# Attention's inverse row sums: spread through device memory, output scaling of a pair moved into the next pair

## What was changed

For all pairs but the last of each attention, the inverse row sums are no longer widened and transposed. SyncE stores them to a tensor in device memory (`inv_d`) and loads them back, broadcast to 64 partitions per head. `rowinv` has two copies. VectorE does `scaled_gate` and `output` of pair i - 1 in the iteration of pair i, after six of the eight logit blocks of pair i + 1, and ScalarE and GpSimd make the two parts of that output later in the iteration. One semaphore (`inv_moved`) counts stores and loads in turn. The last pair keeps the old way. SyncE's program puts each store and load between the mask rows of the first attention, and behind the first weight load of the second group of the output product in the second attention. A semaphore pair (`f_ps`, `f_read`) becomes one, to make room.

```diff
@@ -141,6 +141,7 @@
             return nc.alloc_sbuf_tensor_at(name, shape, dt, offset=at)
 
         K = 1024
+        inv_d = nc.dram_tensor("inv_d", (NH // 2 + AH // 2, 2, T), F32, kind="Internal").ap()
 
         ring_at = cursor[0]
         raw = place("raw", [P, RING, KU, COLS])
...
@@ -193,7 +194,7 @@
         spacer = place("spacer", [P, 8])
         negmax = place("negmax", [P, 2, NB])
         rowsum = place("rowsum", [P, 2, NB])
-        rowinv = place("rowinv", [P, 2, NB])
+        rowinv = place("rowinv", [P, 2, 2, NB])
         sel = place("sel", [MH, MH, P])
         ph = cursor[0]
         room = 229344 - ph
...
@@ -585,6 +588,21 @@
                     last = pool.tensor_tensor(diag, diag, tri[:], ALU.add)
                 last.then_inc(a["mb_ready"], 1)
 
+        def store_inverses(sp, a, i):
+
+            if a["moved0"] + i:
+                sp.wait_ge(inv_moved, 32 * (a["moved0"] + i))
+            sp.wait_ge(a["sum_read"], 2 * i + 2)
+            with nc.allow_non_contiguous_dma(reason="a column per head and token block"):
+                sp.dma_start(inv_d[a["moved0"] + i].rearrange("e (b p) -> p e b", p=P), rowinv[:, i % 2]).then_inc(inv_moved, 16)
+
+        def load_inverses(sp, a, i):
+
+            sp.wait_ge(inv_moved, 32 * (a["moved0"] + i) + 16)
+            if i:
+                sp.wait_ge(a["scaled_ready"], i)
+            sp.dma_start(a["wide"][:], inv_d[a["moved0"] + i].unsqueeze(1).broadcast_to([2, 64, T])).then_inc(inv_moved, 16)
+
         def dsa_rows_sp(sp, a, source):
 
             for i in range(a["pairs"]):
@@ -634,24 +652,26 @@
             def widen(i):
 
                 act.wait_ge(a["sum_read"], 2 * i + 2)
-                act.activation(a["wide"][:].rearrange("p b (e d) -> p b e d", e=2),
-                               rowinv[:].rearrange("p e b -> p b e").unsqueeze(3).broadcast_to([P, NB, 2, 64]), ACT.Copy).then_inc(a["pt_act"], 1)
+                act.wait_ge(a["scaled_ready"], i)
+                act.activation(a["wide"][:].rearrange("p (b e d) -> p b e d", e=2, b=NB),
+                               rowinv[:, i % 2].rearrange("p e b -> p b e").unsqueeze(3).broadcast_to([P, NB, 2, 64]), ACT.Copy).then_inc(a["pt_act"], 1)
 
             if a is dx:
                 exps(0, a["first_order"])
             for i in range(a["pairs"]):
                 more = i + 1 < a["pairs"]
                 copy(i, 0)
-                if i:
-                    high(i - 1)
                 if more:
                     exps(i + 1, a["order"][0])
                 copy(i, 1)
-                widen(i)
+                if not more:
+                    widen(i)
                 beside(i)
                 if more:
                     exps(i + 1, a["order"][1])
                     exps(i + 1, a["order"][2])
+                if i:
+                    high(i - 1)
             high(a["pairs"] - 1)
 
         def warm_products(pe, dst, n=WARM):
@@ -696,9 +716,9 @@
                         pe.wait_ge(a["pt_dve"], 3 * i + n // 2)
                 elif n == 1:
                     if i:
-                        pe.wait_ge(a["scaled_ready"], i)
+                        pe.wait_ge(a["pt_act"], 2 * i)
                 else:
-                    pe.wait_ge(a["pt_act"], 3 * i + 1)
+                    pe.wait_ge(a["pt_act"], 2 * i + 1)
                 for e, s in T_PARTS[n]:
                     for b in range(s, NB):
                         last = pe.transpose(out[:, c:c + P], buffer_of(a["p"], i)[e][:, OFF[b] + s * P:OFF[b] + (s + 1) * P], ident[:])
@@ -707,13 +727,14 @@
 
             def spread_sums(i):
 
-                pe.wait_ge(a["pt_act"], 3 * i + 3)
+                pe.wait_ge(a["pt_act"], 2 * i + 3)
                 for b in range(NB):
-                    last = pe.transpose(aux[:, 1, b * P:(b + 1) * P], a["wide"][:, b, :], ident[:])
+                    last = pe.transpose(aux[:, 1, b * P:(b + 1) * P], a["wide"][:, b * P:(b + 1) * P], ident[:])
                 last.then_inc(a["r_ps"], 1)
 
             def values(i):
                 pe.wait_ge(a["pt_dve"], 3 * i + 2)
+                pe.wait_ge(a["pt_act"], 2 * i + 2)
                 if i:
                     pe.wait_ge(t_ready, CH[a["chunk"]] + i)
                 for s in (0, 1, 3, 2):
@@ -750,7 +771,8 @@
                 else:
                     fill(1)
                 transposes(i, 4)
-                spread_sums(i)
+                if not more:
+                    spread_sums(i)
                 values(i)
 
         def attention_dve(dve, a, beside=lambda i: None):
@@ -769,7 +791,7 @@
             def copy(i, e):
                 dve.wait_ge(a["t_ps"], 5 * i + 2 * e + 1)
                 dve.tensor_copy(a["pT"][:, e, 0:T], aux[:, 0, :]).then_inc(a["pt_dve"], 1)
-                dve.reciprocal(rowinv[:, e, :], rowsum[:, e, :]).then_inc(a["sum_read"], 1)
+                dve.reciprocal(rowinv[:, i % 2, e, :], rowsum[:, e, :]).then_inc(a["sum_read"], 1)
 
             def copy_both(i):
                 dve.wait_ge(a["t_ps"], 5 * i + 5)
@@ -777,8 +799,15 @@
 
             def scaled_gate(i):
 
-                dve.wait_ge(a["r_ps"], i + 1)
-                dve.tensor_tensor(a["scaled"][:], aux[:, 1, :], a["gate"][:, i, :], ALU.mult).then_inc(a["scaled_ready"], 1)
+                if i:
+                    dve.wait_ge(t_ready, CH[a["chunk"]] + i)
+                if i + 1 < a["pairs"]:
+                    dve.wait_ge(inv_moved, 32 * (a["moved0"] + i + 1))
+                    src = a["wide"][:]
+                else:
+                    dve.wait_ge(a["r_ps"], 1)
+                    src = aux[:, 1, :]
+                dve.tensor_tensor(a["scaled"][:], src, a["gate"][:, i, :], ALU.mult).then_inc(a["scaled_ready"], 1)
 
             def output(i):
 
@@ -791,19 +820,20 @@
             soft(0, a["first_order"])
             for i in range(a["pairs"]):
                 more = i + 1 < a["pairs"]
-                if i:
-                    output(i - 1)
                 copy(i, 0)
                 if more:
                     soft(i + 1, a["order"][0])
                 copy(i, 1)
                 if more:
                     soft(i + 1, a["order"][1])
+                if i:
+                    scaled_gate(i - 1)
+                    output(i - 1)
                 copy_both(i)
-                scaled_gate(i)
                 if more:
                     soft(i + 1, a["order"][2])
                 beside(i)
+            scaled_gate(a["pairs"] - 1)
             output(a["pairs"] - 1)
 
         def free_tmp_of(eng, c):
...
@@ -948,7 +978,11 @@
                 if x == 2:
                     fox_rows_sp(sp, fx, (2,))
                 load_unit(sp, S["fox_out"], src_of["fox_out"], 0, 0, x)
-            fox_rows_sp(sp, fx, range(3, fx["pairs"]))
+            for i in range(fx["pairs"] - 1):
+                store_inverses(sp, fx, i)
+                if i + 3 < fx["pairs"]:
+                    fox_rows_sp(sp, fx, (i + 3,))
+                load_inverses(sp, fx, i)
             load_stage(sp, "fox_out", skip=1)
             load_stage(sp, "gu1")
 
@@ -979,7 +1013,13 @@
                 return [(slice(r, r + REL_COPIES), bass.AP(io["rel_u"].tensor, h * P * UROW + P - 1 - r, [[UROW - 1, REL_COPIES], [1, T]]))
                         for r in range(0, P, REL_COPIES)]
             dsa_rows_sp(sp, dx, shifted_rows)
-            load_stage(sp, "mix_out", skip=1)
+            for x in range(len(S["mix_out"].units[1])):
+                if x == 1:
+                    for i in range(dx["pairs"] - 1):
+                        store_inverses(sp, dx, i)
+                        load_inverses(sp, dx, i)
+                load_unit(sp, S["mix_out"], src_of["mix_out"], 0, 1, x)
+            load_stage(sp, "mix_out", skip=2)
             sp.wait_ge(dx["lg_ready"], 4 * AH)
             sp.dma_start(p_in[:], io["p_2"][0, 0].rearrange("(b p) d -> p b d", p=P)).then_inc(p_landed, 16)
             sp.wait_ge(x_ready, 16)
@@ -1532,12 +1572,12 @@
             lead(pool, "gate", split_lo, first_masks, None, unroll=True)
             fox_masks(pool, fx, 1)
             for i in range(fx["pairs"]):
-                if i:
-                    lo_chunks("og", 1, og_hi, og_lo, i - 1)
                 if i + 2 < fx["pairs"]:
                     fox_masks(pool, fx, i + 2)
                 if i < 4:
                     split_lo(pool, S["fox_out"], 0, 0, slice(i, i + 1))
+                if i:
+                    lo_chunks("og", 1, og_hi, og_lo, i - 1)
             lo_chunks("og", 1, og_hi, og_lo, DC - 1)
             output_stage(2, "fox_out", "gu1", "h3", 4)
             lead(pool, "gu1", split_lo, gu_epilogue, "down1", started=True)
```

More of the change, by code:

```diff
@@ L233, in build_program @@
             "pT": place("fox_pT", [P, 2, 1280], at=h_at + 20 * K), "scaled": place("fox_scaled", [P, T], at=h_at + 30 * K),
-            "wide": place("fox_wide", [P, NB, P], at=ph + 94 * K),
+            "wide": place("fox_wide", [P, T], at=ph + 94 * K),
             "gate": gate,
```

(20 more changed lines are left out.)

## What the kernel has to compute

```python
def fox_attention(q, k, v, dcum):          # 16 heads
    logits = einsum('bhqd,bhkd->bhqk', qi, k) * scale
    logits = logits + di[..., :, None] - dcum[..., None, :]
    logits = where(kpos <= qpos, logits, -inf)
    p = softmax(logits)
    return einsum('bhqk,bhkd->bhqd', p, v)
# fox_mixer: y = (o * sigmoid(gate)) @ w_o
# dsa_attention, 8 heads: logits of the selected keys plus a bias by distance, softmax, values
# second_block: ha = dsa_attention(...) * silu(a_z), then the product with w_out
```

## Where the time went without the edit

| what | us |
|---|---|
| three runs, median (lowest to highest) | 1935.28 (1933.6 to 1939.02) |
| span of the profiled execution | 1933.0 |
| TensorE busy | 1894.0 |
| VectorE busy | 783.2 |
| ScalarE busy | 733.7 |
| GpSimd busy | 958.5 |

### One profiled run, no edit

One profiled execution on the slowest core, in us unless ns is written; L12 is line 12 of the kernel. 1 busy time (PEld: TensorE's weight loads), 2 busy tenths in 40 slices (PEclk: granted clock), 3 DMA queues, 4 the chain that ended last, 5 costly groups with the idle time before them and its releaser, 6 DMA issues. The chain is left out here.

```text
span 1933.0 us, 27045 instructions
## 1 busy us (share of the span) xinstructions
PE 1894.0 (98%) x10410; PEld 1589.7 (82%) x10410; DVE 783.2 (41%) x1390; ACT 733.7 (38%) x1201; POOL 958.5 (50%) x550
## 2 busy tenths in 40 slices
PE   7999999999999999999999999999999999999998
PEld 4998888888888878988578888888786988776998
DVE  5666543543344235544735010110227770127213
ACT  4324324422222255455846222222344323347335
POOL 1435653555545435575634555554443443547652
PEclk9999999999999999999999999999999999999999
DMA  9555543656656323225513333323232334321232
GB/s 350 161 169 162 174 156 96 185 179 198 189 175 213 126 86 89 77 88 150 157 54 88 98 98 98 97 88 98 85 82 76 91 102 97 91 75 39 66 103 95
DMA packets 223718, 236.98 MB, mean 123 GB/s; under 512 B 16288, under 2 KB 184008, under 8 KB 223352
## 3 DMA queue, kind: packets, MB, share of 16 engines
q1 hardware_dynamic: 218784, 219.57, 37.6%
q10 hardware_dynamic: 4824, 15.88, 2.5%
HBM read 232.63 MB, written 2.79 MB: 122 GB/s over the span
## 5 line engine op out<-in xcount | busy, mean ns | idle before, releaser
L859 POOL TENSOR_TENSOR w_lo<-raw,w_hi 128x1024 fp32r<-128x1024 f32 (+1 forms) x296 | 718.4, 2441 | 498.8 <-ACT w_hi L852 483.3
L1594 PE MATMUL acc<-hh,w_hi 128*128 128x512 f32 (+1 forms) x1472 | 552.7, 375 | 6.4 <-POOL w_lo L859 3.7
L1594 PE MATMUL acc<-hh,w_lo 128*128 128x512 f32 (+1 forms) x1472 | 546.0, 371 | 0.0
L1594 PE MATMUL acc<-hl,w_hi 128*128 128x512 f32 (+1 forms) x1472 | 545.8, 371 | 0.0
L852 ACT ACTIVATE w_hi<-raw 128x1024 fp32r<-128x1024 f32 (+1 forms) x292 | 304.4, 1052 | 406.9 <-DMA raw<-in_ffn_w_down 158.1
L1594 PEld LDWEIGHTS acc<-hh,w_hi 128*128 128x128 f32 x1472 | 277.3, 188 | 63.6 <-issue 14.8
L1594 PEld LDWEIGHTS acc<-hh,w_lo 128*128 128x128 f32 x1472 | 277.3, 188 | 48.0
L1594 PEld LDWEIGHTS acc<-hl,w_hi 128*128 128x128 f32 x1472 | 277.5, 189 | 46.1 <-issue 0.2
L2186 DVE SCALAR_TENSOR_TENSOR ada_wide<-ada_raw,c_act,ada_wide 128x1024 f32<-128x1024 f32 x84 | 153.8, 1832 | 148.3 <-DMA ada_raw<-in_ada_w 117.8
L1594 PE MATMUL acc<-w_hi,hh 128*128 128x256 f32 x672 | 191.8, 285 | 0.0
L1594 PE MATMUL acc<-w_hi,hl 128*128 128x256 f32 x672 | 190.2, 283 | 0.0
(11 more groups left out here) (561 smaller groups left out, 2840.3 us busy)
## 6 DMA issues: line engine op xcount, KB each, us to landing
raw<-in_ffn_w_gu SPq DMA_DIRECT2D x176, 256.0 KB, 3.2
raw<-in_w_in SPq DMA_DIRECT2D x52, 512.0 KB, 3.6
ada_raw<-in_ada_w SPq DMA_DIRECT2D x50, 512.0 KB, 6.2
raw<-in_ffn_w_down SPq DMA_DIRECT2D x44, 512.0 KB, 3.6
raw<-in_a_w_in SPq DMA_DIRECT2D x32, 512.0 KB, 3.8
ada_raw<-in_ada_w ACTq DMA_DIRECT2D x30, 512.0 KB, 5.7
raw<-in_a_w_out SPq DMA_DIRECT2D x16, 512.0 KB, 3.6
ada_raw<-in_kv_ada_w SPq DMA_DIRECT2D x16, 512.0 KB, 5.4
```

The costliest lines, as they stand in the source:

```text
L859: eng.tensor_tensor(w_lo[:, s, part, :], raw[:, s, part, :], w_hi[:, s, part, :].bitcast(F32), ALU.subtract).then_inc(w_split, 1)
L1594: ins = pe.matmul(out, w, x, start=first and n == 0, stop=last and n == len(pairs) - 1, skip_group_check=check)
```

## Timing with the edit

The kernel now needs 7.0% more time.

The kernel after takes 2070.35 us (median of 4 runs, 2069.53 to 2072.36) against 1936.75 before (median of 4): ratio 1.0701, 95% interval 1.0683 to 1.0718. That is 134 us slower, five times the 27 us that were forecast.

What follows compares the result with a forecast made beforehand. The prediction took the first attention to be paced by mask rows, about 9 us a pair, rising to 13 us rounds: 5 x 4 + 6 = 26, carried as 1935 + 27 = 1962 us, range 1943 to 1982.

Steps and rivals of the forecast that it cites:

- That the mask rows, more than TensorE, set the first attention's pace: Sixteen-head attention: GpSimd waits for each pair's broadcast mask rows, which come 9 to 9.6 us behind those before.
- That the removed transposes and widenings are worth little: Ten of twelve pairs: at most about 6 us gained, mostly hidden by the mask rows in the first attention.
- That the load queues behind the rows, and that this makes a chain: SyncE's queue, first attention: load i lands behind pair i+3's rows; store i+1 and the next rows wait for it.
- The sum's round of 1 us to issue, 10 for rows and 2 for the load, 13 in all: First attention: 13 us a round against about 9, so rounds 1 to 5 lose 4 us each.
- may add some: The store's 4-byte pieces: a possible extra cost, given no size in the sum.
- The load at 2 us: Load of the inverses in each round with mask rows: estimated at 2 us of the 13.
- That loads with no rows in front, and the second attention, cost nothing: Loads 5 and 6 add no loss; the eight-head attention's 3 pairs gain under 2 us, less a late first load.
- 6 us more for the first round: First attention: the first of rounds 1 to 5 loses some 6 us beyond its 4.
- That the moved output scaling is free: VectorE's later output scaling in both attentions: the forecast gave it no term and no size.
- The rival, not slower if the small loads land in 2 to 4 us,: Loads do not queue behind rows; 0.6 us per pair gained, about 1931 us; chances 0.12 faster, 0.06 same.

## Looking back

### Why the prediction was wrong

The main cause is that a pair's store and load were not small transfers but took 8.6 to 9.9 and 7.6 to 9.0 us by themselves, one after the other in one chain of semaphore waits on which VectorE, and behind it every engine, waits. In the second attention, where no mask rows are in between, the three stores and three loads add up to 53.6 us. The stretch from its first to its last value product (probabilities times values on TensorE) is 61.1 us there and was 26.7 before. Without any store and load, but with the rest of the change (a kernel that leaves out the division by the row sums for all pairs but the last), the time was 1955.1 us instead of 2070.4: 115 of the 134 us. The forecast had the direction and the chain right and the size wrong by five times.

- **That the mask rows, more than TensorE, set the first attention's pace: right for part of the pairs.** That GpSimd waited for them does not show it alone, but VectorE waited for GpSimd. In the timeline of the kernel before, five of a pair's eight masks are left at 936.86, so the first head's four are done at 937.31, and VectorE's first logit block of that head starts at 937.36:

```profile
936.86 2.10 POOL L585 TENSOR_TENSOR fox_mb<-fox_mb,tri 128x128 f32<-128x128 f32 x5
...
937.36 0.29 DVE L766 CUSTOM_DVE_ANT_0 fox_p<-acc,fox_mb 128x128 f32<-128x128 f32 x1 [2.26 <-PE acc L664]
```

The view names a product as the releaser, but that head's masks end at the same moment. From one pair's value products to the next it took 9.65 us with this wait, and 8.00 us where VectorE waited only 0.62 us; in the second attention, without such rows, a pair takes 7.9 us.

- **That the removed transposes and widenings are worth little: right.** With the transfers gone (again without the division) and the output scaling in its old place, the stretch of value products was 66.0 us in the first attention, against 65.5, and 25.8 us in the second, against 26.7. A gain of about 1 us can be seen, in the second. In the first the comparison is blurred by a fall of TensorE's granted clock to 0.50 over 2 us.
- **That the load queues behind the rows, and that this makes a chain: right in kind.** With the load issued ahead of the rows the kernel took 2046.5 us, 24 less. And with store and load made short and in that order it still took 1979.5, 24 more than without them: the store still stands behind the rows before it (7.0 us in place of 2.9), and SyncE issues the next rows only after it.
- **The sum's round of 1 us to issue, 10 for rows and 2 for the load, 13 in all: this step failed.** A round took 25.4 us. The store was priced as an issue only, with its pieces as something that "may add some". It has 1024 pieces of 4 bytes; written in 128 pieces of 32 bytes it took 2.0 us in place of 9, the rows behind it were issued in 4.9 to 6.3 us in place of 12.0 to 15.4, and the kernel took 2000.3 us. The Trainium skill (DMA: Bandwidth & Descriptors, Rules for kernel authors) states that a non-contiguous last dimension becomes one descriptor per element. The trace agrees: packets under 512 bytes rose by 10420 (from 16288 to 26708), and ten stores of 1024 make 10240.
- **The load at 2 us: this step failed too.** No row had shown that price; the fastest mask row before took 3.5 us to land. The load copies 256 KB with 2 as the outermost count of its source (the first, slowest dimension of its access pattern) and ran at a DMA share of 0.13 (the mean busy share of 16 DMA engines). As two transfers with 64 outermost it reached 0.59 and took 3.4 us in place of 9.0, and the kernel 2051.6 us. The same section of the Trainium skill says that an outermost dimension below 16 confines a DMA to at most that many engines. The trace agrees, 2 of 16 being 0.125.
- **That loads with no rows in front, and the second attention, cost nothing: wrong for the same reason.** A round without rows took 17.8 us in the first attention, and the second lost 34 us where a gain under 2 was forecast. (The sum also had 6 us more for the first round, from no row, and its 26 us were carried on as 27; beside 134 us neither matters.)
- **That the moved output scaling is free: wrong, a term that the sum left out.** VectorE's scaling of a pair's output went behind six of eight logit blocks of the next pair. TensorE's value products need the one output bank that it empties, and waited 16 us for it in the kernel without transfers. Put back, it gave 6.3 us in the first attention and 9.0 in the second. This is 15 of the 20 us that the change costs without transfers.
- **The rival, not slower if the small loads land in 2 to 4 us,** had the right number for a load split in two (3.4 us), and even then the kernel would not have gained: with short transfers all round it took 1979.5 us.

What stays open: about 5 us outside the attentions. The 512-column products of the output stages took 396 ns instead of 389 after the change, which doubled one tile and so moved all later ones by 32 bytes. With 96 bytes more they took 393, in a stage long before the attentions too. That points to the addresses, but no run moved the tiles alone.

### What to carry to other kernels

Price a transfer by the number of its pieces and by the outermost count of its access patterns, not by its bytes: here 4 KB in 4-byte pieces and 256 KB behind an outermost 2 cost about 9 us each, and 2.0 and 3.4 us in other shapes. A round trip through device memory in a loop is a chain, so count every semaphore wait on it against the loop's period, and look for what else stands on the same queue. When work is moved later, ask who waits for the buffer that it frees.

### What the runs showed of the hardware that was not expected

The packets of a store in 4-byte pieces were over about 2 us after its issue, at 2 GB/s, yet its semaphore came 6 us later, with a DMA share of 0.00 in between (1891 to 1897). So the busy time of this transfer's packets said little of when it had landed. It also held up its queue: issuing eight row transfers took 12.0 to 15.4 us behind it, with one of the eight at up to 9.3, and 4.9 to 6.3 us behind the same bytes in 32-byte pieces.

TensorE's clock fell with the idling. In the rounds of the kernel after it was granted 0.50 to 1.00 of full speed (1.2 and 2.4 GHz). The sixteen value products of a pair took 3.77 to 4.54 us behind a wait of 7 to 16 us, and 2.37 us in the kernel before, where the grant stayed at 1.00 throughout this stretch. In the second attention the chain ran through the transfers, so that the low clock shows on it only at its end: the last pair's value products stood on it for 4.01 us in place of 2.30.
